# Prefix sum of a head as three rounded products, three weight slots in the heads, and a new order of the first transfers

## The chip, the cores and the metric

The kernel runs on the 8 cores of one Trainium2 chip. Every core runs the same program on its own inputs. The metric is the time of the slowest core in microseconds (us) of device time. The profile is one execution, and its rows are of the slowest core (core 3) where nothing else is said.

## What is computed

One inference step of a one-layer encoder, float32 throughout, cut here to what matters:

```
u = rmsnorm(x);  xr, gr, xm, zm, pi, pf, ga, gb = split(u @ w_in)
A = scan of a gated recurrence over conv4(xr), times gelu(gr), @ w_branch_a
B = 8 heads: k, q from silu(conv4(xm)); v from xm
    state C = sum over keys of weight * v k^T;  h = (scores v + q C) / normaliser
    times sigmoid(zm), @ w_branch_b
x  = x + (sigmoid(ga) A + sigmoid(gb) B) @ w_out
y  = rmsnorm(x + relu(rmsnorm(x) @ w_mlp_up)^2 @ w_mlp_down)
```

The first seven cores take a prefix of the 1024 positions each and return 148 positions of their own. The eighth core takes the 64 positions of the second sequence.

## The kernel before

**Layout and precision.** Activations lie transposed, 128 features on the partitions and 1024 positions (columns) along a row. A weight chunk is 128 x 1024 numbers, 512 KB. Products over all 1024 columns ("long" products, helper `long_product`, L531) take each factor as a rounded part (`fp32r`) plus the rest of it (`hi` and `lo`) and add three products: hi hi, hi lo, lo hi. ScalarE (ACT) makes the rounded part with a copy (`w_hi_part`, `c_hi`), VectorE (DVE) the rest with a subtraction (`w_lo_part`, `c_lo`). Products over the own 148 columns (`own_product`, L547) use plain float32, which the profile shows as two matmul instructions each.

**Weights.** SyncE (SP) loads the chunks in the order of `load_order`, through a ring of 5 slots (`w_raw`) up to the tail and 25 slots in the tail. Before a transfer SP waits until the chunk held by the slot is used: for a chunk that is split this is the moment when its low part is made (`lo_ok`), for others the end of its product (`used`).

**Order.** The program is written out by hand, one instruction stream for each engine, with semaphores between them. Its stages:
- *First stage* (L598 to L611 on TensorE, PE). The product of the first block `xr 0` and the gate rows go k tile by k tile as the tiles of x arrive. Each x tile is scaled and rounded on ACT (`u_part`), its rest is made on DVE (`u_low`). The first two weight chunks come in pieces: two k tiles, two, four. ACT itself issues the DMA of the 4 KB of gains and of the first piece of both chunks (L859 to L861), SP issues the x tiles with the second and third pieces after tiles 1 and 3. ACT makes the high part of the first piece ahead of x tile 0 (L886, L887).
- *Recurrence* (n = 0 to 7, L625). PE does `long_block(n+1)`, the two products of the pair weights of block n (L647 or L655) and three own products. `long_block(a)` writes PSUM banks 0 and 1 and waits until DVE has taken the block before out of them (`long_out`, semaphore `a_out`). The products of a pair wait for `rec_lo`: DVE's low part of the convolved block (`rec_low_parts`), after ACT's high part (`rec_hi_parts`). On DVE the order within n is `long_out(n+1)`, taps of the convolution, gate operations, `rec_low_parts(n+1)`, `w_lo_part` of the next long chunk, the rest of the gates, the scan. For n = 0, DVE also runs 16 tiny operations on the decay rate (`rate_steps`, L1358 to L1361) and two sets of gate rows (`row_step`, `rows_step`) pass between the engines.
- *Heads* (h = 0 to 7, L703). PE: values of the own keys (L720), transposes of x (L731, banks 4 to 7), keys (L531), queries (L745), one long block (0 < h < 7), transposes of the keys (L755), scores (L760), one more long block (h < 7), the **prefix sum** (L772), an own product as filler, transpose of the sum (L778), another filler, the sum times the value weights (L784), end state (L789), numerators (L796 to L800), and for h < 4 two own products (`wpa`). The prefix sum is seven plain products of 128 x 257: weighted keys `k_pre` (DVE, L1464) and transposed x with a column of ones `xt` (copied from PSUM by ACT, L1070).
- *Tail*: own products only (`wpb`, `wout`, `up`, `down`), L810 to L834.

Of the kernel before, what the change touches and what calls it, by code (L numbers as in the profile page):

```python
# [25 lines left out]
P = 128  # L26
# [6 lines left out]
DK = 128  # L33
# [140 lines left out]
PAIR_SLOT = TAIL_SLOTS  # L174


def slot_of(i):
# [5 lines left out]
    return (len(RING) + j) % SLOTS if j < SLOTS else j  # L183
# [18 lines left out]
def build(nc, x_t, small_d, limits_d, w_d, c0_d, rows_d, y_d, conv_d, hlast_d, c_d, m_d):  # L202
# [13 lines left out]
    warm = sb("warm", [P, 1])  # L216
    w_raw = sb("w_raw", [P, SLOTS, CHUNK])
# [60 lines left out]
    with ExitStack() as st:  # L278
# [19 lines left out]
        xv_lo = sb_in(st, "xv_lo", [P, 2, OWN_KC * P], F32R)  # L298
        kf = sb_in(st, "kf", [P, COLS])
# [5 lines left out]
        xt = sb_in(st, "xt", [P, STATE_KC, VW])  # L305
# [6 lines left out]
        k_pre = sb_in(st, "k_pre", [P, STATE_KC, DK])  # L312
# [49 lines left out]
    v_one = sem("ml_v_ones")  # L362
    wv_in = [sem(f"value_weights_in{j}") for j in range(2)]
# [61 lines left out]
    def _(sp):  # L425
        def weights(i):
# [84 lines left out]
    def _(pe):  # L511
# [191 lines left out]
        for h in range(HEADS):  # L703
# [38 lines left out]
            pe.wait_ge(v_out, 3 * h + 2)  # L742
# [10 lines left out]
            pe.wait_ge(k_out, h + 1)  # L753
# [14 lines left out]
            pe.wait_ge(kt_out, 2 * h + 2)  # L768
            pe.wait_ge(v_out, 3 * h + 3)
            pe.wait_ge(v_one, 2)  # L770
            for c in range(STATE_KC):
                mm = nc.tensor.matmul(ps[:, 5, 0:VW], k_pre[:, c, :], xt[:, c, :], start=(c == 0), stop=(c == STATE_KC - 1))  # L772
            mm.then_inc(state_mm, 1)

            filler(h, 0)
            pe.wait_ge(g_out, h + 1)
            for b in range(2):
                mm = nc.tensor.transpose(ps[:, 6, b * P:(b + 1) * P], g_sb[:, b * P:(b + 1) * P], small[:, S_ID:S_ID + P])  # L778
            mm.then_inc(gt_mm, 1)
            filler(h, 1)  # L780
            pe.wait_ge(gt_out, h + 1)
            pe.wait_ge(wv_in[h % 2], 16 * (h // 2) + 16)
            for b in range(2):
                mm = nc.tensor.matmul(ps[:, 5, 0:DV], g_t[:, b, :], w_v[:, h % 2, b * DV:(b + 1) * DV], start=(b == 0),  # L784
                                      stop=(b == 1))
            mm.then_inc(c_mm, 1)
            pe.wait_ge(sw_ok, h + 1)
            for c in range(OWN_KC):
                mm = nc.tensor.matmul(ps[:, 4, 0:VW], k_end[:, c, :], vo[:, c, :], start=(c == 0), stop=(c == OWN_KC - 1))  # L789
            mm.then_inc(end_mm, 1)  # L790
# [49 lines left out]
    def _(act):  # L840
# [44 lines left out]

        first_hi(0)  # L886
        u_part(0)  # L887
# [23 lines left out]
        w_hi_part(("xr", 1))  # L911
        act.wait_ge(c_dve, 1)
# [89 lines left out]
        for n in range(KB):  # L1002
            if n == 0:
                for k in range(2):
                    row_step(k)
            w_hi_part(a_name(n + 3))
            if n + 1 < KB:
                rg_tap0(n + 1)
            else:
                x_in_parts(0)  # L1010

# [5 lines left out]
            a(g_i[:], long_c, ACT.Sigmoid, i_ok, bias=rg(n, 6))  # L1017
            act.wait_ge(r_ok, n + 1)
# [13 lines left out]
            if n + 1 < KB:  # L1032
                rec_hi_parts(n + 1)
            else:
# [4 lines left out]
            if n == 0:  # L1039
                row_step(3)  # L1040
# [19 lines left out]
        for h in range(HEADS):  # L1060
# [23 lines left out]
            if more:  # L1084
                x_in_parts(2 * h + 2)
                w_hi_part(("kqv", h + 1))
# [48 lines left out]
    def _(dve):  # L1135
# [67 lines left out]
        first_lo(0)  # L1203
        dve.wait_ge(gain_in, 16)
        u_low(0)
        u_low(1)
# [135 lines left out]
        for n in range(KB):  # L1342
# [12 lines left out]
            if n == 0:  # L1355
                dve.wait_ge(gate_sum, 1)
                tt(r_f[:], r_F[:], rstd[0:G_ROWS], ALU.mult, gate_rows)
                dve.wait_ge(c_act, 1)  # L1358
                for k in range(1, C_STEPS):
                    dve.wait_ge(c_dve, k)  # L1360
                    rate_steps[k]().then_inc(c_dve, 1)  # L1361
# [14 lines left out]
            if n + 1 < KB:  # L1376
                own_scaled(n + 1)
                rec_low_parts(n + 1)
# [47 lines left out]
        V.memset(xt[:, :, DV:], 1.0).then_inc(v_one, 1)  # L1426
        V.memset(vo[:, :, DV:], 1.0).then_inc(v_one, 1)
        w_lo_part(("xm", 3))
        long_out(KB + 2, ml(2, 5, TAIL))
# [11 lines left out]
        for h in range(HEADS):  # L1441
            more, r = h + 1 < HEADS, rb[:, h % 2, :]

            dve.wait_ge(rb_in[h % 2], 16 * (h // 2) + 16)
# [19 lines left out]
            tt(k_pre[:], keys[:, 0:STATE_KC, :], weight(E_PRE, STATE_KC), ALU.mult, kt_out)  # L1464
# [8 lines left out]
            tt(qn[:], s_w[:, 0, :], s_w[:, 1, :], ALU.add, qn_ok)  # L1473

# [225 lines left out]
```

## Time and profile before

| | us |
|---|---|
| median of 3 runs (719.04 to 719.16) | 719.1 |
| the profiled execution's own time | 718.65 |
| its span on the slowest core (core 3) | 716.8 |
| spans of the 8 cores | 710.7 to 716.8 |
| TensorE busy / VectorE / ScalarE, core 3 | 698.3 / 413.7 / 297.5 |
| end of the first stage on PE, core 3 | 33.1 |
| mean granted TensorE clock, 8 cores | 0.988 to 0.996 |
| largest waits of PE, core 3: start / block 1 (L655) / end / keys of head 0 | 5.5 / 2.1 / 1.1 / 0.5 |

How to read it: a row of the timeline gives start, duration, engine, line, operation, tiles written and read, and in brackets the idle time of the engine just before it with what ended it. L842, L1139 and L1142 are helpers of ACT and DVE, so the tile names tell which step a row is. A matmul's duration includes its way through the array, so the spacing of starts, not the duration, is what one costs. PEclk is the granted clock of TensorE as a share of 2.4 GHz; 0.50 is 1.2 GHz.

### The profile page before, as it was taken

Reading aid. Unit: us, or ns where it says so; the run is one execution under the profiler, and the core shown is the slowest. Engines: PE = TensorE matmul, PEld = TensorE weight load, DVE = VectorE, ACT = ScalarE, POOL = GpSimd, SP = SyncE. Lnnn points to the kernel's source line nnn. Section 1 sums busy time; section 2 is a strip of 40 time slices with the busy share of each in tenths; the row PEclk is TensorE's granted clock in tenths of the full one; section 3 lists DMA queues with packets and bytes.
Section 4 is the critical chain, followed back from the end, with each engine's and each line's share of the span. In section 5 each row is a group of like instructions: output and inputs, shape, how many; then the busy total and the mean of one; then the engine's idle time right before and its main releaser. Section 6 shows DMA issues by size and latency. Waiting matters only on the chain.

```text
span 716.8 us, 10388 instructions; the slowest of 8 cores (710.7 to 716.8 us)
## 1 busy us (share of the span) xinstructions
PE 698.3 (97%) x4265; PEld 631.7 (88%) x4265; DVE 413.7 (58%) x624; ACT 297.5 (42%) x406; POOL 17.6 (2%) x37
## 2 busy tenths in 40 slices
PE   6999899999999999999999999999999999999994
PEld 5887788888888898988989888898999999999994
DVE  3978999878879855738557385775723122110112
ACT  5837977767885542334423343352410121110001
POOL 0000000000010000000000000000100000000000
PEclk8999999999999999999999999999999999999998
DMA  8633433334323160521615206050477999999001
GB/s 256 203 129 125 125 103 89 112 102 132 119 69 119 46 165 34 133 91 52 163 35 128 90 16 160 16 131 31 140 229 216 338 341 310 348 323 331 2 1 35
DMA packets 31567, 100.14 MB, mean 140 GB/s; under 512 B 4056, under 2 KB 6640, under 8 KB 31520
## 3 DMA queue, kind: packets, MB, share of 16 engines
q1 hardware_dynamic: 29040, 94.32, 42.2%
q0 software_dynamic: 1648, 4.66, 2.9%
q8 instruction: 34, 0.56, 0.3%
q10 hardware_dynamic: 832, 0.49, 0.2%
q14 instruction: 13, 0.11, 0.1%
HBM read 97.75 MB, written 1.71 MB: 139 GB/s over the span
## 4 chain that ended last, share of the span: by engine, by line
PE 88%; ACT 2%; DVE 2%; issue 1%; DVEq 0%; ACTq 0%
PE ps L531 38%; PE ps L547 37%; PE ps L772 3%; PE ps L731 2%; PE ps L720 2%; PE ps L796 1%; PE ps L755 1%; PE ps L789 1%; PE ps L784 1%; PE ps L745 1%; PE ps L760 1%; PE ps L798 1%; DVE xc L1139 1%; DVE pre L1142 0%; ACT L842 0%
## 5 line engine op out<-in xcount | busy, mean ns | idle before, releaser
L531 PE MATMUL ps<-u,w_hi 128*128 128x512 f32 x736 | 199.4, 393 | 0.2
L531 PEld LDWEIGHTS ps<-u,w_hi 128*128 128x128 f32 x736 | 136.7, 188 | 29.2 <-issue 1.8
L531 PE MATMUL ps<-u,w_lo 128*128 128x512 f32 x368 | 113.4, 389 | 0.0
L547 PEld LDWEIGHTS ps<-u_own,w_raw 128*128 128x128 f32 x640 | 83.3, 190 | 1.7 <-issue 0.5
L547 PE MATMUL ps<-u_own,w_raw 128*128 128x148 f32 x640 | 84.6, 289 | 0.0
L531 PEld LDWEIGHTS ps<-u,w_lo 128*128 128x128 f32 x368 | 69.1, 188 | 14.8
L1139 DVE SCALAR_TENSOR_TENSOR conv<-xm_raw,small,conv 128x1024 f32<-128x1024 f32 x48 | 61.6, 1284 | 4.6 <-ACT conv L842 1.0
L1142 DVE TENSOR_TENSOR xm_raw<-ps,rstd 128x1024 f32<-128x1024 f32 x16 | 19.6, 1225 | 67.2 <-PE ps L531 51.5
L842 ACT ACTIVATE conv<-xm_raw,small 128x1024 f32<-128x1024 f32 x16 | 19.9, 1243 | 83.6 <-DVE xm_raw L1142 83.6
L1142 DVE TENSOR_TENSOR w_lo<-w_raw,w_hi 128x1024 fp32r<-128x1024 f32 (+2 forms) x34 | 35.1, 1031 | 13.5 <-ACT w_hi L842 13.5
L842 ACT ACTIVATE w_hi<-w_raw 128x1024 fp32r<-128x1024 f32 (+2 forms) x37 | 31.9, 867 | 19.7 <-PE ps L531 12.9
L1142 DVE TENSOR_TENSOR hid<-t_act,ps 128x148 f32<-128x148 f32 x32 | 9.9, 308 | 52.3 <-ACT t_act L842 52.3
L1142 DVE TENSOR_TENSOR t_two<-ps,r 128x148 f32<-128x148 f32 x8 | 2.5, 312 | 55.2 <-PE ps L547 55.2
L1139 DVE SCALAR_TENSOR_TENSOR xc<-pre,small,xc 128x1024 f32<-128x1024 f32 x24 | 30.7, 1280 | 5.9 <-ACT xc L842 4.3
L842 ACT ACTIVATE t_act<-ps 128x148 f32<-128x148 f32 x32 | 9.4, 294 | 54.6 <-PE ps L547 54.6
L842 ACT ACTIVATE pre<-conv 128x1024 f32<-128x1024 f32 x16 | 16.9, 1059 | 34.6 <-DVE conv L1139 34.6
L842 ACT ACTIVATE sq<-x 128x148 f32<-128x148 f32 x16 | 5.1, 318 | 59.1 <-DVE x L1142 59.1
L547 PE MATMUL ps<-xg,tail_p 128*128 128x148 f32 x208 | 26.5, 289 | 0.0
L547 PEld LDWEIGHTS ps<-xg,tail_p 128*128 128x128 f32 x208 | 26.3, 190 | 0.0
L842 ACT ACT_TABLE_LOAD x20 | 25.7, 1283 | 0.4
L772 PE MATMUL ps<-xt,k_pre 128*128 128x257 f32 x112 | 25.6, 379 | 0.0
L547 PE MATMUL ps<-hid,tail_p 128*128 128x148 f32 x192 | 24.3, 289 | 0.0
(246 smaller groups left out, 1183.3 us busy)
## 6 DMA issues: line engine op xcount, KB each, us to landing
w_raw<-in_w SPq DMA_DIRECT2D x91, 512.0 KB, 5.2
tail_p<-in_w SPq DMA_DIRECT2D x36, 512.0 KB, 16.2
tail_u<-in_w SPq DMA_DIRECT2D x16, 512.0 KB, 15.4
tail_s<-in_w SPq DMA_DIRECT2D x16, 512.0 KB, 14.8
x_raw<-in_x_t SPq DMA_DIRECT2D x8, 512.0 KB, 10.0
w_raw<-in_w SPq DMA_DIRECT2D x10, 256.0 KB, 3.4
w_v<-in_w SPq DMA_DIRECT2D x8, 256.0 KB, 4.2
rb<-out_rows POOLq DMA_DIRECT2D x8, 223.0 KB, 4.0
```

What stands on the lines that cost most here:

```text
L531: mm = nc.tensor.matmul(ps[:, bank + half, :], wp, xp[:, half * HALF:(half + 1) * HALF], start=(k == 0 and t == 0), stop=(k == len(pairs) ...
L547: mm = nc.tensor.matmul(out, w[:, k * P:(k + 1) * P], x(k), start=(first and k == 0), stop=(last and k == KB - 1))
L720: mm = nc.tensor.matmul(ps[:, 3, c * DV:(c + 1) * DV], l, r, start=(b == 0 and t == 0), stop=(b == 1 and t == 2))
L731: mm = nc.tensor.transpose(ps[:, 4 + c // 2, at:at + P], xm_raw[:, b, TAIL + c * P:TAIL + (c + 1) * P], small[:, S_ID:S_ID + P])
L745: mm = nc.tensor.matmul(ps[:, 4, 0:Q_COLS], wp, xp[:, COLS - Q_COLS:], start=(b == 0 and t == 0), stop=(b == 1 and t == 2))
L755: mm = nc.tensor.transpose(long_b[:, c * P:(c + 1) * P], kf[:, c * P:(c + 1) * P], small[:, S_ID:S_ID + P])
L760: mm = nc.tensor.matmul(ps[:, 4, Q_COLS + c * OWN:Q_COLS + (1 + c) * OWN], kf[:, (OWN_K0 + c) * P:(OWN_K0 + c + 1) * P], qs[:], start=True ...
L772: mm = nc.tensor.matmul(ps[:, 5, 0:VW], k_pre[:, c, :], xt[:, c, :], start=(c == 0), stop=(c == STATE_KC - 1))
L784: mm = nc.tensor.matmul(ps[:, 5, 0:DV], g_t[:, b, :], w_v[:, h % 2, b * DV:(b + 1) * DV], start=(b == 0), stop=(b == 1))
L842: nc.scalar.activation(out, in_, f, **kw).then_inc(inc, 1)
L1139: V.scalar_tensor_tensor(out, in0, scalar, in1, op0, op1).then_inc(inc, 1)
L1142: V.tensor_tensor(out, in0, in1, op).then_inc(inc, 1)
```

## The change

1. **Prefix sum.** `xt` and `k_pre` become rounded (`fp32r`) tiles. DVE adds `xt_low` in two parts for each head (128 x 1024 and 128 x 768: PSUM minus `xt`), and `kp_lo` (128 x 896). The weighted keys go to a tile `kp` that lies on the keys `kf` (so DVE waits for the scores), ACT copies it to `k_pre`, DVE subtracts. PE does 21 rounded products of 258 columns for the 7 plain ones of 257. The queries (L745) now wait for the first `xt_low`, since they write the same PSUM bank. In the last head the order of fillers and small products changes.
2. **Ring.** From chunk `xm 3` on, the ring has 3 slots, and `xt_lo` lies on the other two. The tail's first chunks move by two slots.
3. **First transfers.** SP issues x tile 0, the gains, the first pieces, x tile 1, the second pieces; ACT issues none. ACT and DVE treat x tile 0 before the first pieces. The small constants are loaded before chunks 5 and 2.
4. **Around n = 0.** The 16 rate steps move ahead of the reciprocal of the norm (L1225). `rec_hi_parts(1)` and `rec_low_parts(1)` move forward, `w_hi_part(a_name(3))` moves from the head of ACT's n = 0 to behind its square root, the tap copy goes ahead of two row steps.

The diff, cut to its core:

```
@@ ring
+HEAD_SLOTS = 3
+HEAD_RING0 = RING.index(AT["xm", 3])
...
-        return RING.index(i) % SLOTS
+        r = RING.index(i) - HEAD_RING0
+        return RING.index(i) % SLOTS if r < 0 else r % HEAD_SLOTS
...
@@ SP
         for j in range(KB):
             sp.dma_start(x_raw[:, j, :], x_t[j]).then_inc(x_in[j], 16)
-            if j in (1, 3):
+            if j == 0:
+                sp.dma_start(small[:, S_GAIN:S_GAIN + KB], small_d[:, S_GAIN:S_GAIN + KB]).then_inc(gain_in, 16)
+            if j in (0, 1, 3):
                 for i in range(2):
-                    piece(sp, j // 2 + 1, i)
-        for i in (3, 4, 5, 2):
+                    piece(sp, (j + 1) // 2, i)
+        for i in (3, 4):
             weights(i)
...
+        for i in (5, 2):
+            weights(i)
@@ PE
-            pe.wait_ge(v_out, 3 * h + 2)
+            pe.wait_ge(xt_lo_ok, 2 * h + 1)
...
+            def prefix_sum():
+                pe.wait_ge(kt_out, 3 * h + 3)
+                pe.wait_ge(xt_lo_ok, 2 * h + 2)
+                pe.wait_ge(v_one, 4)
+                for c in range(STATE_KC):
+                    k, x = (k_pre[:, c, :], kp_lo[:, c, :]), (xt[:, c, :], xt_lo[:, c, :])
+                    for t, (kp, xp) in enumerate(terms(k, x)):
+                        mm = nc.tensor.matmul(ps[:, 5, 0:XW], kp, xp, start=(c == 0 and t == 0),
+                                              stop=(c == STATE_KC - 1 and t == 2))
+                mm.then_inc(state_mm, 1)
...
+            if h + 1 < HEADS:
+                prefix_sum()
+                filler(h, 0)
+                transpose_sum()
+                filler(h, 1)
+                times_value_weights()
+                end_products()
+            else:
+                pe.wait_ge(kt_out, 3 * h + 2)
+                filler(h, 0)
+                prefix_sum()
+                filler(h, 1)
+                transpose_sum()
+                end_products()
+                times_value_weights()
@@ ACT
-        act.dma_start(small[:, S_GAIN:S_GAIN + KB], small_d[:, S_GAIN:S_GAIN + KB]).then_inc(gain_in, 16)
-        for i in range(2):
-            piece(act, 0, i)
...
+        u_part(0)
         first_hi(0)
-        u_part(0)
...
-            if n == 0:
-                for k in range(2):
-                    row_step(k)
-            w_hi_part(a_name(n + 3))
+            if n:
+                w_hi_part(a_name(n + 3))
             if n + 1 < KB:
                 rg_tap0(n + 1)
...
+            if n == 0:
+                for k in range(2):
+                    row_step(k)
...
             a(g_i[:], long_c, ACT.Sigmoid, i_ok, bias=rg(n, 6))
+            if n == 0:
+                rec_hi_parts(1)
...
             a(g_th[:], g_th[:], ACT.Sqrt, gain_ok, scale=-1.0)
             if n == 0:
+                w_hi_part(a_name(3))
                 row_step(3)
...
+            act.wait_ge(kt_out, 3 * h + 1)
+            if h:
+                act.wait_ge(state_mm, h)
+            a(k_pre[:], kp[:], ACT.Copy, k_out)
@@ DVE
-        first_lo(0)
         dve.wait_ge(gain_in, 16)
         u_low(0)
+        first_lo(0)
...
-        w_lo_part(("xr", 1))
         dve.wait_ge(small_in, 32)
         rate_steps[0]().then_inc(c_dve, 1)
+        w_lo_part(("xr", 1))
+        dve.wait_ge(c_act, 1)
+        for k in range(1, C_STEPS):
+            dve.wait_ge(c_dve, k)
+            rate_steps[k]().then_inc(c_dve, 1)
...
+            if n == 0:
+                rec_low_parts(1)
...
+        def xt_low(h, part):
+            c0, c1, bank = ((0, 4, 4), (4, STATE_KC, 6))[part]
+            dve.wait_ge(v_out, 3 * h + part + 2)
+            if h:
+                dve.wait_ge(state_mm, h)
+            out_x = flat(bank, 2).rearrange("p (c v) -> p c v", v=DV)[:, 0:c1 - c0, :]
+            tt(xt_lo[:, c0:c1, 0:DV], out_x, xt[:, c0:c1, 0:DV].bitcast(F32), ALU.subtract, xt_lo_ok)
+        xt_low(0, 0)
         w_lo_part(("xm", 3))
+        xt_low(0, 1)
...
+            if h:
+                xt_low(h, 0)
+                xt_low(h, 1)
...
-            tt(k_pre[:], keys[:, 0:STATE_KC, :], weight(E_PRE, STATE_KC), ALU.mult, kt_out)
+            dve.wait_ge(s_mm, h + 1)
+            tt(kp[:], keys[:, 0:STATE_KC, :], weight(E_PRE, STATE_KC), ALU.mult, kt_out)
...
+            dve.wait_ge(k_out, 2 * h + 2)
+            dve.wait_ge(kt_out, 3 * h + 1)
+            tt(kp_lo[:], kp[:], k_pre[:].bitcast(F32), ALU.subtract, kt_out)
```

## Rows read from the trace of the kernel before

**Rows 1.** PE's waits, core 3: total us, times, longest
```profile
PE ps L576 <- DVE u L1139: 5.5, 1, 5.5
```

**Rows 2.** Windows, core 3, PE alone: us, busy, granted clock, DMA share, GB/s
```profile
76.00:77.00 1.00, 1.00 (x4) 0.50 0.57 168
```

**Rows 3.** The same two views on core 7
```profile
PE ps L576 <- DVE u L1139: 3.8, 2, 3.3
...
74.00:76.00 2.00, 2.00 (x13) 1.00 0.79 236
```

**Rows 4.** Timeline of ACT and PE, start and first stage
```profile
10.54 0.42 ACT L842 ACTIVATE w_hi<-w_raw 128x256 fp32r<-128x256 f32 x1 [0.83 <-DMA w_raw<-in_w]
...
12.58 1.19 PE L576 MATMUL ps<-u,w_hi 128*128 128x512 f32 x2 [5.47 <-DVE u L1139]
...
33.14 4.19 PE L547 MATMUL ps<-u_own,w_raw 128*128 128x148 f32 x32
```

**Rows 5.** DMA issued from 0.7 to 1.1 us: KB each, us to landing
```profile
x_raw<-in_x_t SPq DMA_DIRECT2D x1, 512.0 KB, 5.7
```

**Rows 6.** Timeline of DVE: low part of the last x tile
```profile
27.09 1.28 DVE L1139 SCALAR_TENSOR_TENSOR u<-x_raw,small,u 128x1024 fp32r<-128x1024 f32 x1
```

**Rows 7.** Timeline of ACT, n = 0
```profile
59.32 1.15 ACT L842 ACTIVATE r_f<-r_f,small 8x1024 f32<-8x1024 f32 x1
...
66.02 1.15 ACT L842 ACTIVATE g_th<-g_r,c 128x1024 f32<-128x1024 f32 x1
...
74.39 1.06 ACT L842 ACTIVATE g_th<-g_th 128x1024 f32<-128x1024 f32 x1
```

**Rows 8.** Timeline of DVE, n = 0 and n = 1
```profile
59.07 1.17 DVE L1166 SCALAR_TENSOR_TENSOR c<-c 128x8 f32<-128x8 f32 x6
...
62.72 2.69 DVE L1139 SCALAR_TENSOR_TENSOR xc<-pre,small,xc 128x1024 f32<-128x1024 f32 x2 [0.34 <-ACT xc L842]
...
74.25 1.22 DVE L1142 TENSOR_TENSOR w_lo<-w_raw,w_hi 128x1024 fp32r<-128x1024 f32 x1
...
79.81 1.22 DVE L1142 TENSOR_TENSOR pre<-ps,rstd 128x1024 f32<-128x1024 f32 x1
...
92.54 1.21 DVE L1142 TENSOR_TENSOR rx_lo<-xc,rx_hi 128x1024 fp32r<-128x1024 f32 x1
```

**Rows 9.** Timeline of PE: the pair's products of n = 1 and n = 2
```profile
74.39 0.73 PE L531 MATMUL ps<-rx_hi,pair_hi 128*128 128x512 f32 x2 [2.05 <-DVE rx_lo L1142]
...
95.79 0.63 PE L531 MATMUL ps<-rx_hi,pair_hi 128*128 128x512 f32 x2
...
98.57 6.20 PE L547 MATMUL ps<-u_own,w_raw 128*128 128x148 f32 x48
```

**Rows 10.** Timeline of PE, head 0
```profile
224.06 0.28 PE L720 MATMUL ps<-w_hi,xv_hi 128*128 128x256 f32 x1
...
225.49 1.69 PE L731 MATMUL ps<-small,xm_raw 128*128 128x128 f32 x14
...
232.40 1.18 PE L531 MATMUL ps<-u,w_hi 128*128 128x512 f32 x4
...
243.40 3.21 PE L772 MATMUL ps<-xt,k_pre 128*128 128x257 f32 x14
246.45 2.17 PE L547 MATMUL ps<-u_own,w_raw 128*128 128x148 f32 x16
```

**Rows 11.** Timeline of DVE and ACT, head 0
```profile
243.66 1.23 DVE L1142 TENSOR_TENSOR xm_raw<-ps,rstd 128x1024 f32<-128x1024 f32 x1 [1.81 <-issue]
...
246.65 0.39 ACT L842 ACTIVATE g_sb<-ps 128x257 f32<-128x257 f32 x1
```

**Rows 12.** Timeline of DVE and PE, end of head 5, start of head 6
```profile
477.26 0.31 DVE L1139 SCALAR_TENSOR_TENSOR rec<-nd,rb 128x148 f32<-128x148 f32 x1
...
479.66 0.23 PE L745 MATMUL ps<-xc_hi,w_hi 128*128 128x148 f32 x1
479.95 0.65 DVE L1139 SCALAR_TENSOR_TENSOR e_w<-rb,ecol,small 128x148 f32<-128x148 f32 x2
```

More of the change, by code:

```diff
@@ L216, in build @@
     warm = sb("warm", [P, 1])
+    with ExitStack() as st:
+        sb_in(st, "head_slots", [P, HEAD_SLOTS, CHUNK])
+        xt_lo = sb_in(st, "xt_lo", [P, STATE_KC, XW], F32R)
     w_raw = sb("w_raw", [P, SLOTS, CHUNK])
@@ L298, in build @@
         xv_lo = sb_in(st, "xv_lo", [P, 2, OWN_KC * P], F32R)
+        with ExitStack() as st2:
+            kp_lo = sb_in(st2, "kp_lo", [P, STATE_KC, DK], F32R)
+        with ExitStack() as st2:
+            kp = sb_in(st2, "kp", [P, STATE_KC, DK])
         kf = sb_in(st, "kf", [P, COLS])
@@ L311, in build @@
         qn = sb_in(st, "qn", [P, OWN])
-        k_pre = sb_in(st, "k_pre", [P, STATE_KC, DK])
+        k_pre = sb_in(st, "k_pre", [P, STATE_KC, DK], F32R)
         k_end = sb_in(st, "k_end", [P, OWN_KC, DK])
@@ L766, in _ @@
                 branch_b(TAIL0 + 1)
[L768 to L789, printed above, removed]
@@ new lines, in transpose_sum, with times_value_weights @@
+            def transpose_sum():
+                pe.wait_ge(g_out, h + 1)
+                for b in range(2):
+                    mm = nc.tensor.transpose(ps[:, 6, b * P:(b + 1) * P], g_sb[:, b * P:(b + 1) * P],
+                                             small[:, S_ID:S_ID + P])
+                mm.then_inc(gt_mm, 1)
+            def times_value_weights():
+                pe.wait_ge(gt_out, h + 1)
+                pe.wait_ge(wv_in[h % 2], 16 * (h // 2) + 16)
+                for b in range(2):
+                    mm = nc.tensor.matmul(ps[:, 5, 0:DV], g_t[:, b, :], w_v[:, h % 2, b * DV:(b + 1) * DV],
+                                          start=(b == 0), stop=(b == 1))
+                mm.then_inc(c_mm, 1)
@@ new lines, in end_products @@
+            def end_products():
+                pe.wait_ge(sw_ok, h + 1)
+                for c in range(OWN_KC):
+                    mm = nc.tensor.matmul(ps[:, 4, 0:VW], k_end[:, c, :], vo[:, c, :], start=(c == 0),
+                                          stop=(c == OWN_KC - 1))
+                mm.then_inc(end_mm, 1)
+            if h + 1 < HEADS:
[13 more added lines that the diff above has]
+                times_value_weights()
@@ L911, in _ @@
         w_hi_part(("xr", 1))
+        act.wait_ge(small_in, 32)
         act.wait_ge(c_dve, 1)
@@ L1085, in _ @@
                 x_in_parts(2 * h + 2)
+            act.wait_ge(kt_out, 3 * h + 1)
+            if h:
+                act.wait_ge(state_mm, h)
+            a(k_pre[:], kp[:], ACT.Copy, k_out)
+            if more:
                 w_hi_part(("kqv", h + 1))
@@ L1357, in _ @@
                 tt(r_f[:], r_F[:], rstd[0:G_ROWS], ALU.mult, gate_rows)
[L1358 to L1361, printed above, removed]
             rows_step(0)
@@ L1377, in _ @@
                 own_scaled(n + 1)
-                rec_low_parts(n + 1)
+                if n:
+                    rec_low_parts(n + 1)
             else:
@@ L1425, in _ @@
         dve.wait_ge(hout_ok, 2 * KB)
-        V.memset(xt[:, :, DV:], 1.0).then_inc(v_one, 1)
+        ones_of = lambda n: ones[:, 0:STATE_KC * n].rearrange("p (c v) -> p c v", v=n)
+        tt(xt[:, :, DV:VW], ones_of(1), ones_of(1), ALU.mult, v_one)
+        tt(xt[:, :, VW:], ones_of(1), ones_of(1), ALU.subtract, v_one)
         V.memset(vo[:, :, DV:], 1.0).then_inc(v_one, 1)
+        for slot in range(HEAD_SLOTS, SLOTS):
+            name = ORDER[max(i for i in RING if SLOT[i] == slot)]
+            if name in SPLIT:
+                dve.wait_ge(lo_ok, split_done(name))
+            else:
+                dve.wait_ge(used, used_by(*name))
+        tt(xt_lo[:, :, DV:], ones_of(XW - DV), ones_of(XW - DV), ALU.subtract, v_one)
+        def xt_low(h, part):
[6 more added lines that the diff above has]
+        xt_low(0, 0)
         w_lo_part(("xm", 3))
+        xt_low(0, 1)
         long_out(KB + 2, ml(2, 5, TAIL))
```

23 lines of the change are left out of this document (14 added, 9 removed).

## The prediction

> **What bounds it now.** I read the page first: TensorE (PE) is busy for 698.3 of 716.8 us, so the time is PE's own work plus its few waits, and an engine beside it matters only where PE comes to wait for it. The view of PE's waits then names those: 5.5 us at the start [rows 1], 2.05 for `rx_lo` of block 1 [rows 9], 0.5 for the keys of head 0, 1.1 near the end. The windows show what follows a wait: the granted clock is 0.50 (1.2 GHz) from about 75.6 to 79.0, after the wait for `rx_lo` [rows 2], which costs half of 3.4 us, 1.7, on top. Core 7 had a wait of 3.3 at the start and one of 2.1 there and kept 1.00 [rows 3]. So a wait of some 2 us may cost 1.7 more, or nothing. The timelines give the rest: how early DVE and ACT are at each point where PE needs them. About 0.2% (1.4 us) is what a measurement of this kernel can tell from no change.
>
> **First transfers.** PE starts at 12.58 and ends the first stage at 33.14 [rows 4]. ACT begins with the two first pieces, of which the second is ready only at 10.54, though x tile 0 landed 5.7 after its issue at 0.75, at 6.45 [rows 4, 5]. With x tile 0 first and the gains just behind it, I put ACT's start at 6.5, its two halves at 1.3, the pieces at 0.85, DVE 0.6 behind: PE starts near 9.1 instead of 12.58. That is not kept in full, since ACT and DVE feed PE tile by tile and tiles 2 to 7 carry the same bytes before them as now. Following the same chain of copies from the landing of tile 3 (near 13.8, worked out from the view of DMA issues) DVE ends the low part of tile 7 at 25.7 instead of 28.4 [rows 6]; PE then has one k tile left plus what it is behind, and ends at 29.0 to 29.4. Gain **3.9**, between 2.7 (the tile 7 difference alone) and 4.1. The three DMAs that move to SP delay its later issues by about 1.3 us, beside transfers already queued; the constants arrive earlier and are needed at about 31. The 16 rate steps, 0.2 each [rows 8], 3.1 together, fall into DVE's idle time of 5.2 before the reciprocal; about 0.8 is left, so they cost nothing. If that cover were gone, each us would delay the convolution of block 0.
>
> **Around n = 0.** Times here are in the trace's own time; all lies 3.9 earlier. ACT's second row step ends at 60.47 [rows 7], DVE's row step follows to 61.7, then three taps and a row step, which took from 62.72 to 67.7 [rows 8], now end at 66.7. ACT's `rx_hi` ends at 67.7, DVE's `rx_lo` at 69.0. PE wants it at 72.34 (74.39 less 2.05 [rows 9]). So that wait goes, and its slow clock: 2.05 + 1.7 = 3.75. But what is late next? ACT's tanh starts at 67.7 instead of 66.02; from it to the end of the square root took 9.4 [rows 7], less 1.4 for `pair_hi` and `rx_hi`, which now lie ahead: 75.7. Only then comes the high part of `xr 3`, 76.7. DVE waits for it with the rest of the gates, the scan and `long_out(2)` queued behind: from the low part at 74.25 to the end of `long_out(2)` at 81.0 it took 6.8 [rows 8], now from 76.75 to 83.5. PE does the pair in 2.78 and three own products in 6.05 [rows 4, 9] and stands at `long_block(3)` at 81.2: a **new wait of 2.35** for `a_out`. DVE then works without a break from `long_out(2)` at 79.81 to `rx_lo` at 93.75 [rows 8], now from 82.3 to 96.25. PE's long block takes 10.9 (11.0 between two starts [rows 10]), 83.55 to 94.5: a **second wait of 1.75**. If the clock falls after the first, the second shrinks by as much. PE starts the pair of n = 2 at 96.3 instead of 95.79: the moved steps are a **loss of 0.5**, not a gain of 3.75. From n = 3 on PE's period of 19.7 is longer than DVE's and the lead is regained.
>
> **Prefix sum.** 14 matmuls of 257 columns now take 3.05 (243.40 to 246.45), 0.218 each; twelve rounded ones of 256 columns took 1.43 (224.06 to 225.49), 0.119 each [rows 10]. 21 x 0.1195 = 2.51, so 0.54 saved a head, **4.3** in eight. The Trainium skill (TensorE: Matmul & The Clock Gate, "Back-to-back issue gap") gives the columns divided by 2.4 GHz plus 2.5 ns; an estimate by it is 110 ns each, 0.74 a head, and the sum would be 1.6 lower. The rows of this case, each matmul with its own weight load, decide for 0.119.
>
> **DVE in the heads.** It gets 1.2 + 0.9 for `xt_low` and 1.0 for `kp_lo` (by the widths and the 1.22 for 1024 columns [rows 8]), ACT 0.95 for `k_pre`. In head 0 DVE works without a break up to its wait of 1.81 before `long_out(KB+3)` [rows 11]. Added before it: 2.1, small constants 0.3, `kp_lo` 1.0, a wait for ACT's copy 0.6: 4.0, less 1.8: 2.3 late. ACT's copy of the sum (`g_sb`), queued behind that block's tap, moves from 246.65 [rows 11] to 249.0 and ends at 249.4; PE, after the sum and one filler of 2.0, is there at 248.0: 1.4 of wait, and 0.4 more behind it for `cst`. **1.8 lost**. In heads 1 to 4 DVE's idle time before `long_out` (2.3 each) covers the 1.3 added, and the two `wpa` products (4.0) lie between the numerators and the queries. Nothing is lost. In heads 5 to 7 these products are missing. DVE's five operations of the normaliser run from 477.26 to 479.95 and PE stands at its queries at 479.66 [rows 12]. Now the queries wait for `xt_low`, which is queued behind those five. With the 0.54 saved, DVE ends them at 479.4, `xt_low` at 480.65; PE is there at 479.1: **1.5 of wait** in heads 5 and 6. In head 7 DVE has one subtraction less ahead, though a copy of ACT (the high part of the convolved block) sets its pace: 1.05. Together **4.05**. The reordering in head 7 costs at most 0.1.
>
> **Ring.** A chunk alone lands 3.5 after its issue in the heads. The closest case is `xm 2h+4`, whose slot comes free with the low part of `kqv`, 5.4 before ACT wants it: covered. The tail has two chunks fewer ahead when it starts, against a lead of 9 us: 0.
>
> **Sum.** 718.65 - 3.9 + 0.5 - 4.3 + 1.8 + 4.05 = 716.8 for the profiled execution. Its median is 0.45 above it: **717.2**.
>
> **Rivals.**
> (a) *The small waits are hidden*: DVE and ACT prove a little earlier in the heads and only the waits around n = 0 remain: 717.2 - 5.85 = 711.4. For it: the margins are 1 to 1.5 us. Against: the queue orders are fixed in the program. Chance 0.15. With the waits of n = 0 gone too (2.35 + 1.75 and the rest), 707: 0.07.
> (b) *Slower: the clock falls after the new waits.* There are four or five of 1.05 to 1.75 us that no second wait absorbs; each fall costs 1.7, as the one at 76 did, and the slowest of eight cores counts. From two falls on core after core the result is 720.6, with four 724. For it: six of eight cores fell after the 2.05. Against: none did after 0.5, and core 7 not after 3.3 [rows 3]. Chance 0.25. The same page of the Trainium skill ("HAM oscillation") lets the clock fall only after idle stretches longer than any that I forecast; by that this rival would be nil and the sum stays; rows 2 disagree with it.
> (c) *The start does not come forward*: the gains or tile 0 land no earlier than the pieces did, or another core, whose start was already early, sets the time: 3.9 is lost, 721.1. Chance 0.08.
>
> **Numbers.** Forecast 0.45, its own range 714.0 to 719.0 (start 1.2 less, waits 0.5 off each). Faster by over 0.2% (below 717.7): 0.28 of the forecast's 0.45, all of (a): 0.50. Slower (above 720.5): two thirds of (b), most of (c): 0.24. Within: 0.26. The range 710.5 to 722.5 leaves out 707 and the top of (b).
>
> **What would show it.** Prefix sum: 21 matmuls in 2.5. First stage ending near 29 on core 3, the wait at the start 2 instead of 5.5. No wait of PE for `rx_lo` of block 1, but one of 2.35 for `pre` (L1142) just after, and 1.75 for `rx_lo` of block 2. `g_sb` in head 0: 1.4. Waits for `xt_lo` of 1.5, 1.5 and 1.05 at the queries of heads 5 to 7, none in 1 to 4. The granted clock after each. The forecast is wrong if PE shows no wait for `xt_lo`, or new ones for weights.

## The result and the profile after

The changed kernel is **slower**: ratio to the kernel before 1.0035, 95% interval 1.0020 to 1.0049, so 2.5 us more, about 721.5. Forecast was 717.2 with 0.24 for slower; the time lies inside the range of 710.5 to 722.5. The profiled execution took 722.04, the longest of the four behind the ratio (720.99 to 722.04), against 718.65 before, so profile against profile says 3.4. Executions in which cores of a die ran at a lower clock throughout are left out of every ratio below, and where a run has little else (`e_n0fix`, `u_n0`, `u_n0_again`) only its other cores are read.

The slowest core is now core 0. Its waits, in the view of PE's waits (total us, times, longest):

```profile
PE ps L765 <- DVE xt_lo L1198: 3.7, 3, 1.4
PE ps L596 <- DVE u L1195: 3.2, 2, 2.4
PE ps L551 <- DVE pre L1198: 2.5, 1, 2.5
PE ps L804 <- ACT g_sb L891: 1.5, 1, 1.5
PE ps L551 <- DVE rx_lo L1198: 1.5, 1, 1.5
PE ps L885 <- ACT sq L891: 1.1, 1, 1.1
```

Every wait that the prediction named is there: `xt_lo` at the queries of heads 5 to 7, `pre`, `g_sb` of head 0, `rx_lo` of block 2 (that of block 1, [rows 9], is gone). So is one of its two signs of being wrong, a new wait for weights: 0.7 on core 6 (see "Ring" below). The timeline of PE on core 0 gives the start, the end of the first stage and the last matmuls; they answer to [rows 4], where the stage ended at 33.14.

```profile
7.66 0.71 PE L596 MATMUL ps<-u,w_hi 128*128 128x512 f32 x2
...
15.97 1.19 PE L596 MATMUL ps<-u,w_hi 128*128 128x512 f32 x2 [2.38 <-DVE u L1195]
...
31.21 1.04 PE L567 MATMUL ps<-u_own,w_raw 128*128 128x148 f32 x7
...
709.34 0.52 PE L885 MATMUL ps<-sq,ones 128*128 128x148 f32 x2 [1.11 <-ACT sq L891]
```

Before, core 3's last pair of matmuls stands at

```profile
708.05 0.52 PE L836 MATMUL ps<-sq,ones 128*128 128x148 f32 x2 [1.11 <-ACT sq L842]
```

This cuts the span into three parts, used for every run below: **start** (to the end of the first stage), **middle** (from there to the end of the last matmul) and **tail** (from there to the end of the span).

| slowest core | start | middle | tail | span |
|---|---|---|---|---|
| before, core 3 | 33.1 | 675.4 | 8.3 | 716.8 |
| after, core 0 | 31.2 | 678.6 | 10.4 | 720.2 |
| forecast change | -3.9 | +2.05 | 0 | |
| measured change | -1.9 | +3.2 | +2.1 | |

The three misses, 2.0, 1.15 and 2.1, are the difference between the 716.8 of the sum and the 722.04. They are read from one execution of each kernel, and 0.9 of them is what this execution lies above the mean of the other three, 721.1. The tail was in no term. The output stores show it; first core 3 before, from the view of DMA (issues with KB and us to landing), then core 3 after:

```profile
out_y<-y_out ACTq DMA_DIRECT2D x1, 222.0 KB, 3.6
out_y<-y_out SPq DMA_DIRECT2D x1, 222.0 KB, 4.4
out_y<-y_out SPq DMA_DIRECT2D x1, 148.0 KB, 3.1
```

```profile
out_y<-y_out ACTq DMA_DIRECT2D x1, 222.0 KB, 5.6
out_y<-y_out SPq DMA_DIRECT2D x1, 222.0 KB, 6.4
out_y<-y_out SPq DMA_DIRECT2D x1, 148.0 KB, 3.7
```

The same bytes take some 2 us longer. The view of cores says when the others end:

```profile
core 0: 720.2 us, clock 0.992
core 1: 718.1 us, clock 0.992
core 2: 718.6 us, clock 0.994
core 3: 718.9 us, clock 0.995
```

Before, the last matmuls of the eight cores were spread over 5.3 us; now over 1.6.

### The profile page after: what moved, and what is told of

Its sections match the earlier page's. It is cut to its first block, busy times and chain, and to the rows that moved or that the text cites. A ratio compares the mean times of both kernels' runs of the same rounds, so it can differ in the third digit from the quotient of the medians.

```text
span 720.2 us, 10574 instructions; the slowest of 8 cores (717.0 to 720.2 us)
## 1 busy us (share of the span) xinstructions
PE 694.5 (96%) x4321; PEld 629.1 (87%) x4321; DVE 438.1 (61%) x650; ACT 305.0 (42%) x414; POOL 17.6 (2%) x37
## 4 chain that ended last, share of the span: by engine, by line
PE 78%; DVE 10%; ACT 3%; issue 2%; DVEq 0%; ACTq 0%
PE ps L567 35%; PE ps L551 33%; PE ps L796 2%; DVE xc L1195 1%; DVE conv L1195 1%; PE ps L740 1%; PE ps L751 1%; PE ps L775 1%; PE ps L813 1%; PE ps L821 1%; DVE xt_lo L1198 1%; PE ps L765 1%; PE ps L845 1%; DVE xc_lo L1195 1%; DVE w_lo L1198 1%
## 5 line engine op out<-in xcount | busy, mean ns | idle before, releaser
L551 PEld LDWEIGHTS ps<-u,w_hi 128*128 128x128 f32 x736 | 136.7, 188 | 31.9 <-issue 4.5
L891 ACT ACTIVATE w_hi<-w_raw 128x1024 fp32r<-128x1024 f32 (+2 forms) x37 | 31.9, 866 | 9.5 <-PE ps L551 7.9
L567 PE MATMUL ps<-hid,tail_p 128*128 128x148 f32 x224 | 28.5, 289 | 0.0
L567 PEld LDWEIGHTS ps<-hid,tail_p 128*128 128x128 f32 x224 | 28.3, 190 | 0.0
L891 ACT ACT_TABLE_LOAD x20 | 25.7, 1283 | 0.4
L567 PE MATMUL ps<-xg,tail_p 128*128 128x148 f32 x192 | 24.3, 289 | 0.0
L567 PEld LDWEIGHTS ps<-xg,tail_p 128*128 128x128 f32 x192 | 24.2, 190 | 0.0
```

The costliest lines, as they stand in the source:

```text
L551: mm = nc.tensor.matmul(ps[:, bank + half, :], wp, xp[:, half * HALF:(half + 1) * HALF], start=(k == 0 and t == 0), stop=(k == len(pairs) ...
L567: mm = nc.tensor.matmul(out, w[:, k * P:(k + 1) * P], x(k), start=(first and k == 0), stop=(last and k == KB - 1))
L891: nc.scalar.activation(out, in_, f, **kw).then_inc(inc, 1)
```

## The experiments

**The three parts alone.** `e_start` is the kernel before with only the new order of the first transfers and copies; `e_n0` has only the part about the first gate step; `e_prefix` only the prefix sum and the ring.

```
e_start:  SP: x 0, gains, pieces 0, x 1, pieces 1, ...   ACT: u_part(0) ahead of first_hi(0)
e_n0:     rate steps early; rec_hi_parts(1), rec_low_parts(1) forward; w_hi_part(a_name(3)) behind Sqrt
e_prefix: xt_lo, kp_lo, k_pre rounded; 21 matmuls; HEAD_SLOTS = 3
```

> Only the first part of the change: SyncE issues x tile 0, the gains, the first pieces, x tile 1 and so on, and ScalarE and VectorE split x tile 0 ahead of the pieces; the rest is the kernel before. Theory A (read from the two traces): the tiles from 1 on land 1 to 2 us later than before, so the first stage ends at 30 to 31.2 on every core instead of between 29.2 and 33.1; the slowest core's last matmul comes 1.9 us earlier, but all cores then finish closer together and their y stores take up to 2 us longer: a profiled execution of 718 to 719.5. Rival B (the prediction's term): the first stage ends 3.9 us earlier on the slowest core, 714.8.

> Only the part about the first gate step: rate steps early, the parts of pair block 1 forward, the weight split behind the square root, the small table ahead of two weight chunks. Theory A: the wait for rx_lo of block 1 goes, the waits for pre (2.4) and rx_lo of block 2 (1.5) come, one clock fall remains on most cores: the last matmul +0.5 on the slowest core, ends as spread out as before, so 719.2 by the profile (ratio 1.0007). Rival B: the clock doesn't fall after the two short waits, then 716 to 717. Rival C: the fall is worse here, above 721.

> Only the prefix sum as three rounded products and the ring of 3 slots. Theory A (head by head from the trace of the changed kernel): -4.4 from the products themselves, against them the waits and their restarts in heads 0, 5, 6 and 7, together +2.6: 721.3 (ratio 1.0037). Rival B (the prediction's terms, waits without a restart cost): +1.55, 720.2. Rival C (the difference lies in the start and the end of the changed kernel, not here): 718.7 or less.

Measured: `e_start` 0.9979 (0.9969 to 0.9989), -1.5 us; `e_n0` 1.0009 (0.9999 to 1.0019), +0.65; `e_prefix` 1.0034 (1.0022 to 1.0046), +2.45. The profiled execution of `e_start`, 717.5, lies a little below theory A's 718 and 2.7 above rival B. `e_n0` came as theory A said. For `e_prefix` the ratio alone doesn't part theory A (1.0037) from rival B (1.0022); the stretches below do. The slowing lies in the prefix sum's part, which the prediction had put at -4.3 + 1.8 + 4.05 = +1.55. Their sum is 1.6, the whole measures 2.5: the intervals are nearly 1 us wide on either side, so this gap is not shown to be real.

By stretches, `e_start` has a middle of 673.9 to 674.1 on cores 1 to 4 and 6, and 675.6 to 675.7 on cores 0, 5 and 7, which differ by the fall of the clock after `rx_lo`. `e_n0` has 676.0 to 676.1 on all eight: +0.5 against the 675.5 of the kernel before with the fall, as forecast, and over 2 against a core without. `e_prefix` has 676.5 without the fall (cores 1 and 4) and 678.1 with it (2, 3 and 6), 2.7 more than the kernel before either way (675.5 with the fall, 673.8 without), and 678.7 to 679.2 on cores 7, 0 and 5: these three have a wait that no run with the old ring shows, core 0 at 301 us:

```profile
300.99 2.25 PE L563 MATMUL ps<-own,w_raw 128*128 128x148 f32 x16 [0.72 <-DMA w_raw<-in_w]
```

It came on one to three cores in eight of the twelve kernels with 3 slots, of 0.2 to 0.7, on none in the five with 5 slots. A wait of 0.7 made the middle 1.0 longer. Cores 7 and 5 are the slowest of `e_prefix`, so part of its +2.45 is the ring's; no run parts the two, as the ring was shortened to make room for `xt_lo`.

**The parts taken back.** `u_start` is the changed kernel with the old start, `u_n0` and `u_n0_again` with the old gate step.

> The changed kernel with the start of the kernel before (ScalarE issues the gains and the first pieces, pieces before x tile 0). Theory A (the start brings the slowest core forward by 2 to 3 us, but half of it is given back when all cores end together): 1 us more than the changed kernel, 722.3 (ratio 1.0045), first stages ending between 29 and 33 and tails of 7.5 to 8.5 us on the slowest core. Rival B (the parts add up: this part alone gave -1.5): 723. Rival C (the new start costs): under 721.

> The changed kernel with the first gate step of the kernel before. Theory A (that part costs 0.5 us where the clock fell before, 2.1 where it did not): first stage end to last matmul 676.5 on cores without a clock fall, 678.1 to 678.7 on those with one, instead of 678.7 on all; time 0.5 to 1 us less than the changed kernel, 720.7. Rival B (it gains when combined with the earlier start): 722 or more.

> The changed kernel with the first gate step of the kernel before, once more. Theory A (on the undisturbed cores of the first run the stretch from the first stage's end to the last matmul was 676.6 to 678.4 instead of 678.7): 0.5 to 1.5 us less than the changed kernel, 720.2 (ratio 1.0015 to 1.003). Rival B: no difference, 1.0035.

`u_start`: 1.0043 (1.0024 to 1.0062), which is the two other parts' 0.65 + 2.45 = 3.1. By that the new start is worth 0.6 in this company and 1.5 alone, but the first figure is the difference of two ratios and uncertain by some 1.7 either way, so the two may as well be equal. The traces show two things that would make it worth less here. One is the middle: the profile of `e_start` has a clock that stayed up around 72 us on five of eight cores, that of the kernel before on two; beside the new gate step that prize is gone, for the middle is 678.6 to 678.7 on seven cores of the changed kernel in any case. The other is the tail, below. The undo of the gate step has no ratio in either run. The cores that can be read show the middle: 676.6 and 676.7 on cores 2 and 3 of `u_n0`, 678.3 to 678.4 on cores 6 and 7 of both, against 678.7. So the gate step costs 0.3 where the clock had fallen and 2.0 where it had not. Its price is not one number.

**The weight split of `xr 3`.** `e_n0fix` puts it into ScalarE's gap ahead of `pair_hi`:

```
 a(g_i[:], long_c, ACT.Sigmoid, ...)
 if n == 0:
+    w_hi_part(a_name(3))
     rec_hi_parts(1)
...
 a(g_th[:], g_th[:], ACT.Sqrt, ...)
-    w_hi_part(a_name(3))
```

> The changed kernel with ScalarE's split of the weights for the third long product moved from behind the square root of block 0 into ScalarE's idle 1.74 us ahead of pair_hi. Theory A: g_i*g_th and the scan on VectorE start 2.1 us earlier, the wait for pre shrinks from 2.4 to 0.3 us, the wait for rx_lo of block 2 (1.5) and the clock fall go with it: 3.8 to 4 us less than the changed kernel on each core, about 718.1. Rival B: the slack is taken by another wait (a DMA of weights or ScalarE's later conversions), gain under 1.5 us: above 720.5.

There is one execution to compare, 718.3, and cores 6 and 7 of the profiled one. On core 7, the waits:

```profile
PE ps L551 <- DVE rx_lo L1198: 1.5, 1, 1.5
...
PE ps L551 <- DVE pre L1198: 0.4, 1, 0.4
```

The wait for `pre` went from 2.5 to 0.4, but `rx_lo` of block 2 kept its 1.5, and the middle is 676.6: 2.1 gained, half of theory A. PE's wait moved with DVE: DVE works without a break from `pre` to `rx_lo`, so both come 2.1 earlier and the distance stays. Theory A had treated the second wait as a consequence of the first; it is DVE's own length in block 1. What does follow the first wait is the clock. In the changed kernel, cores 0, 2, 3 and 5 show both waits and a granted clock of 1.00 from 76 to 96 us; core 1 waits 2.44 once, and then

```profile
80.00:84.00 4.00, 3.61 (x11) 2.88 (x12) 3.77 (x6) 3.44 (x4) 0.00 (x0) 0.68 0.73 207
84.00:86.00 2.00, 2.00 (x9) 1.59 (x8) 2.00 (x3) 1.98 (x2) 0.00 (x0) 0.79 0.00 0
86.00:88.00 2.00, 2.00 (x10) 1.66 (x9) 2.00 (x3) 1.90 (x3) 0.00 (x0) 1.00 0.00 0
```

(windows of core 1: us, busy time of PE, its weight loads, DVE, ACT and POOL, then the granted clock.) Its second wait is absent, and its middle is 678.6 like theirs.

**The heads.** `e_heads` is the changed kernel with two reorderings:

```
 DVE, end of head h:
+    xt_low(h + 1, 0); xt_low(h + 1, 1)
     (the five operations of the normaliser)
 ACT, head 0:
-    x_in_parts(3)
     a(g_sb[:], ps[:, 5, 0:VW], ACT.Copy, g_out)
+    x_in_parts(3)
```

> The changed kernel, with VectorE's two xt_lo subtractions of the next head ahead of the five normaliser operations, and in head 0 ScalarE's copy of the prefix sum ahead of x_in_parts(3). Theory A: the three waits of the queries for xt_lo (3.7 us, with their restarts 5) go and the wait for g_sb (1.5) goes: first stage end to last matmul 678.7 minus 6.5, 672.2; time 6 to 6.5 us less than the changed kernel, 715.2. Rival B: the values' conversions on ScalarE come last anyway, or the normaliser's delay moves the numerators or the gates: half of it or less, above 718.

0.9967 (0.9946 to 0.9989), median 715.5. That this is near theory A's 715.2 is luck: by the ratios the gain is 4.9, and the middle fell by 4.6 to 674.1, not by 6.5. The waits of core 3:

```profile
PE ps L551 <- DVE pre L1201: 2.4, 1, 2.4
PE ps L847 <- DVE cst L1198: 1.4, 1, 1.4
```

The `xt_lo` waits are gone, and so is the one for `g_sb`, but in its place PE waits 1.36 for `cst`. In the timeline of DVE, head 0, it is seen why:

```profile
246.21 4.07 DVE L1198 SCALAR_TENSOR_TENSOR conv<-xm_raw,small,conv 128x1024 f32<-128x1024 f32 x3
250.20 0.42 DVE L1201 TENSOR_TENSOR xv_lo<-xm_raw,xv_hi 128x256 fp32r<-128x256 f32 x1
250.53 0.21 DVE L1198 SCALAR_TENSOR_TENSOR cst<-c,rb,g_sb 128x1 f32<-128x1 f32 x1
```

The start state stands behind three taps that run without a gap. Copying the sum earlier on ScalarE only moved the wait to the engine that was late all along: the stretch from the prefix sum of head 0 to head 1 took 16.3 as in the changed kernel. The whole 4.6 comes from the two subtractions, 1.7 in head 5, 1.65 in head 6 and 1.2 in head 7.

**The output stores.** `b_nostores` and `a_nostores` are the two kernels without two of their three output stores (tiles 0 to 4 of `y` are not stored).

> The kernel before without two of its three output stores (the first 2 and the middle 3 of 8 output tiles are not stored; the last 3 are). With its cores ending 5 us apart, theory A (the stores of cores that end together slow each other) gives it 1 to 1.5 us less than before, 717 (ratio 0.998); the time from TensorE's last matmul to the end of the span goes from 7 to 9.5 us to 6 to 7. Rival B (the end is set by something else than the stores' bytes): no difference between this kernel and before.

> The changed kernel without the same two of its three output stores. Theory A: 2.5 to 3.5 us less than the changed kernel, 718.5 to 719 (ratio 1.000 to 1.001 to before), with 6.5 to 7.5 us from the last matmul to the end of the span instead of 9.4 to 10.3: the difference between changed and before shrinks by about 1.5 us against that of the pair with stores. Rival B: the same gap of 2.5 us between the two kernels as with stores, and a tail of 9 us or more.

0.9984 (0.9929 to 1.0039; two executions) and 0.9999 (0.9979 to 1.0019). The gap between the kernels shrinks from 2.5 us to 1.1 with wide intervals; the tails, which are read from one execution each, are clearer: 6.2 to 6.7 and 6.0 to 7.6, where with all stores they were 6.9 to 9.4 and 8.4 to 10.4. So the stores are part of the tail's length in both kernels; who slows whom is a second question.

Which cores are in each other's way shows when the tails in the profiles of the twelve kernels that have a ratio and all their stores are sorted by how far apart the cores 0 and 1, 2 and 3, 4 and 5, 6 and 7 end their last matmuls:

| distance of the two cores | pairs | mean tail (range) |
|---|---|---|
| 2.6 us or more | 15 | 7.2 (6.7 to 7.8) |
| 1.6 to 2.5 | 7 | 7.8 (7.4 to 8.1) |
| 0.8 to 1.5 | 14 | 8.6 (7.8 to 10.2) |
| 0.7 or less | 12 | 9.5 (9.0 to 10.0) |

The first and the last class don't overlap. Paired otherwise (0 with 3, 1 with 2 and so on) the means are 7.5, 8.3, 8.2 and 8.7 with ranges that do. The kernel before shows it too: its cores 6 and 7 ended the first stage 1.9 apart, but only core 6 had the fall of the clock, so their last matmuls came 0.3 apart, and their tails are 9.4, where its other six have 6.9 to 8.3. The distance isn't all of it: core 0 of the changed kernel, 1.3 from core 1, has the longest tail of all, 10.4, and the classes of its distance and of that of core 3 before (2.3) differ by 0.8, not by 2.1. The rates agree. Below, GB/s in 40 slices, first `u_start` on core 7, from 709 to 719 us, whose neighbour ended 3.8 earlier, then the changed kernel on core 3, from 709 to 722 us, 0.4 from its neighbour:

```profile
GB/s 0 0 0 0 0 0 0 0 0 0 0 0 0 0 0 0 0 0 0 0 0 0 45 277 242 296 298 339 317 305 258 45 35 0 0 0 0 0 0 0
```

```profile
GB/s 0 0 0 0 0 0 0 0 2 242 228 297 200 109 102 129 128 126 98 98 89 15 2 0 0 0 0 0 0 0 0 0 0 0 0 0 0 0 0 0
```

That two neighbours share their memory's bandwidth is what the Trainium skill says (HBM Reference, "Specifications (TRN2)"); an estimate by its per-core share has the stores of both still run at 358 GB/s each, and here they show 90 to 130. The measurement decides: stores of both together are slower than one core's alone.

The same pairs go with the spread before. In each, one core ended its first stage at 29.2 to 30.8 and its neighbour 1.9 to 2.8 later or earlier; in the changed kernel the distance is 0.2 to 1.3. With the old order one core of a pair lost the start, and this put the pair's ends apart. This is read from the traces; no kernel here moves one core of a pair alone, so it was not tried by itself.

**Where the later landings come from.** `e_actstart` is the changed kernel with ScalarE issuing the gains and the first two pieces again.

```
 SP: -  gains; pieces 0 behind x 0
 ACT: + act.dma_start(gains); for i in range(2): piece(act, 0, i)
```

> The changed kernel, but ScalarE issues the gains and the first two pieces, as in the kernel before, in parallel with SyncE. Theory A (one queue of 12 issues carries the bytes slower than two): x tile 7 lands at 21 instead of 23 us, the first stage ends up to 1 us earlier on the slowest core. Rival B (the later landing comes from all cores' transfers colliding, whatever the queue): tiles land as in the changed kernel, 22.7 to 23.2. In both the whole differs from the changed kernel by less than 1.5 us.

1.0022 (1.0002 to 1.0042), median 719.4: 0.9 below the changed kernel by the ratios, inside their intervals. By the traces x tile 7 lands at 22.0 on the average of the eight cores, against 22.9 in the changed kernel and 21.4 before. But the changed kernel's is the latest of its kind: `e_start`, `e_heads`, `e_all` and `a_nostores`, with the same single queue, average 22.1 to 22.4, and `e_all_act` below 21.9 against the 22.1 of `e_all`. So one queue costs 0.2 to 0.8 us of the landings, between theory A's 2 and rival B's nothing. The latest first stage ended at 30.5, within what the same four kernels with the single queue gave (30.0 to 30.8), and `e_all_act` has 31.7. The pairs' ends lay 0.9 to 1.7 apart and the tails were 7.3 to 8.6.

**All repairs.** `e_all` adds three edits to `e_heads`: the weight split as in `e_n0fix`; VectorE's third row step of block 1 behind the low parts of block 2; and in head 0 the start state between the second and the third tap. `e_all_act` has `e_actstart`'s start besides.

```
 DVE, n == 1:   rows_step(2)  moved behind rec_low_parts(2)
 DVE, head 0:   x_lo(3, lambda step: start_state() if step == 1 else None)
```

> The changed kernel with all repairs: the third long product's weight split early, the row step of block 1 behind the parts of block 2, VectorE's xt_lo ahead of the normaliser, head 0's copy of the prefix sum ahead of x_in_parts(3), and head 0's start state between the taps of the next head. Theory A: every wait named goes: 678.7 minus 2.1 (pre), 1.8 (rx_lo of block 2), 4.6 (as with the heads' repair alone), 1.4 (cst of head 0): 668.8 from the first stage's end to the last matmul, so 710.5 to 711.5 (ratio 0.990). Rival B: VectorE is full in these stretches and one of the waits comes back elsewhere: 713 or more.

> The same, with the gains and the first two pieces issued by ScalarE again. Theory A (two queues carry the tiles 1 us faster, but the slowest core's first stage ends within 0.5 us of the other version's): 0 to 0.5 us less than the kernel with all repairs. Rival B: the first pieces on a second queue delay x tile 0 as in the kernel before, 1 us or more slower.

0.9895 (0.9875 to 0.9914), median 710.3, and 0.9887 (0.9865 to 0.9909), 709.8: both beat the kernel before by about 1%, and their intervals overlap. The middle of `e_all` is 669.2 to 669.5 on seven cores, 0.4 to 0.7 above theory A's, and 670.0 on core 1, which waits 0.5 for weights. The waits left on core 3 of `e_all`:

```profile
PE ps L596 <- DVE u L1198: 2.5, 2, 1.9
PE ps L885 <- ACT sq L891: 1.1, 1, 1.1
PE ps L589 <- POOL eps_c L494: 1.0, 1, 1.0
PE ps L775 <- ACT kf L891: 0.5, 1, 0.5
PE ps L551 <- DVE pre L1201: 0.4, 1, 0.4
PE ps L551 <- DVE rx_lo L1201: 0.3, 1, 0.3
PE ps L813 <- ACT g_t L891: 0.2, 1, 0.2
```

**The repaired parts alone.** `n_rep` is `e_n0` and `p_rep` is `e_prefix` with the repairs that belong to each.

> The kernel before with only the part about the first gate step, repaired (weight split for the third long product early, row step of block 1 behind the parts of block 2). Theory A: the waits of 2.0 to 2.4 us and the fall of the clock are gone on all cores: 675.5 minus 3.2, 672.3, on every core; time 715.5 to 716.5 (ratio 0.996). Rival B: the clock falls all the same: 674 and 717.5.

> The kernel before with only the prefix sum as rounded products and the ring of 3 slots, repaired in the heads (xt_lo ahead of the normaliser operations, head 0's copy and start state forward). Theory A: the products' own gain of 8 times 0.55 and nothing against it, also the old small wait: 675.5 minus 4.4 from first stage's end to last matmul, 671 with the fall of the clock and 669.5 without; time 714.5 (ratio 0.994). Rival B: the repairs only undo the waits that the change brought in part: 717 or more.

`n_rep` 0.9970 (0.9957 to 0.9983), middle 672.7 to 672.9 on all eight cores; `p_rep` 0.9948 (0.9925 to 0.9971; three executions), middle 670.4 without the fall of the clock and 671.9 to 672.5 with it. From the 675.5 of before that is -2.7 and -3.5, together 669.3: what `e_all` shows. Theory A had 672.3 and 671. The products alone give 8 times 0.55 = 4.4, of which `p_rep` lacks 0.9. By the starts of each head's value products and prefix sum, 0.5 of it is lost in head 0 (0.2 of that a wait for `g_t`), nothing in heads 1 to 6, and the rest behind the values of head 7, where the change reorders the fillers.

## Why the prediction was wrong, step by step

- **Direction.** The sum came out at -1.9 net, the chip at +2.5 to +3.4. The prediction had two of the three parts as losses itself (+1.55 and +0.5) and paid for them with the start's 3.9; that term gave 1.5 alone (`e_start`) and 1.9 on the slowest core, and the losses came out 1.15 larger. No rival took place as described: (a) did not, since none of the small waits was hidden; (b) did not, since the clock fell nowhere in the heads (it fell at the start of core 0, where no rival had it); and (c) came nearest: another core now sets the time, as it said, core 0, whose first stage ended at 29.4 before and at 31.2 after. But (c) put the whole loss of 3.9 there; half of it was, and the rest of the miss lay in the tail and the heads.
- **"First transfers", the 3.9: mis-sized, half of it.** The profiled slowest core gained 1.9; over the profiles the latest first stage ended at 31.9 to 34.5 with the old start (before, `e_n0`, `e_prefix`, `u_start`, `n_rep`, `p_rep`, `b_nostores`) and at 30.0 to 31.2 with the new one (after, `e_start`, `e_heads`, `e_all`, `a_nostores`), 2.5 less on average. I followed the chain of copies of core 3 from its old landings, and took it that the tiles from 2 on would land as before. They land up to 2 us later, 0.2 to 0.8 of it from the single queue. So DVE ended the low part of tile 7 at 27.0 on core 0, not at 25.7. PE was then to need 3.3 to 3.7; seven cores needed 3.0 to 3.1, core 0 needed 4.2, and that is the clock. First DVE of core 0, then the windows of PE on core 0 and on core 3:

```profile
25.73 1.28 DVE L1195 SCALAR_TENSOR_TENSOR u<-x_raw,small,u 128x1024 fp32r<-128x1024 f32 x1
```

```profile
16.00:17.00 1.00, 1.00 (x3) 0.50 0.95 311
```

```profile
16.00:17.00 1.00, 1.00 (x6) 1.00 0.96 334
```

  After the wait of 2.38 shown above the granted clock of core 0 was 0.50 from about 15.8 to 19.2; the other seven cores stayed at 1.00 in their first stages and ended them at 29.6 to 30.3. This is what made core 0 the last. The prediction read only the fall at 75.6, but core 3 before also ran its start at 0.50, from about 10.7 to 17.6: from its first product with x to the end of the stage it took 20.6, the four cores without such a fall 19.0. So its lateness was in part a slow clock, and in part the lost start, and its gain was larger than what the change gives.
- **"Sum": a term was missing, the end.** The prediction wrote of a core's PE time as if the stores behind it were constant. They took 2.1 more on the slowest core. That the evened start is the reason is read from the pairs, not tried by itself, and by the classes of the table it accounts for some 0.8 of the 2.1; the rest stays open. As an error in kind it is the larger one: a gain of the slowest core at the start was counted once, and the cost of all cores arriving together not at all.
- **"Around n = 0": right.** Forecast +0.5 with waits of 2.35 and 1.75; measured +0.5 with 2.45 and 1.5, and on the cores with a fall the second wait was absorbed, as it said. Whether the clock falls stays open: it fell after 2.44 on core 1 and not after 2.45 on core 3. The Trainium skill (TensorE: Matmul & The Clock Gate, "HAM oscillation") has it fall only after longer gaps than these, and the windows of core 1 disagree.
- **"Prefix sum": right.** The 21 matmuls took 2.50 (forecast 2.51): 241.12 to 243.62 on core 3. The formula behind the 110 ns stands in the Trainium skill (TensorE: Matmul & The Clock Gate, "Back-to-back issue gap") for an isolated matmul; in this stream, with a weight load before each, the spacing is 0.119 us.

```profile
241.12 0.28 PE L796 MATMUL ps<-xt,k_pre 128*128 128x258 f32 x1
...
243.50 0.28 PE L796 MATMUL ps<-xt,kp_lo 128*128 128x258 f32 x1
243.62 0.79 PE L567 MATMUL ps<-u_own,w_raw 128*128 128x148 f32 x5
```

- **"DVE in the heads": right in mechanism, 1.1 too small.** `xt_lo` 1.4, 1.4 and 0.9 at the queries against 1.5, 1.5 and 1.05; `g_sb` 1.5 against 1.4. Yet the middle lost 7.1 in heads 0, 5, 6 and 7, not 1.8 + 4.05 = 5.85: 2.1 in head 0, 1.7 each in heads 5 and 6, and 1.6 in head 7, of which 0.35 is there without the wait too (`e_heads`) and goes to the reordering, forecast as at most 0.1. And a wait costs more than its idle time. From the first value product of heads 5 and 6 to the prefix sum it takes 1.67 more, with 1.39 of wait:

```profile
479.48 0.34 PE L765 MATMUL ps<-xc_hi,w_hi 128*128 128x148 f32 x1 [1.39 <-DVE xt_lo L1198]
479.66 0.28 PE L765 MATMUL ps<-xc_lo,w_hi 128*128 128x148 f32 x1
479.77 0.28 PE L765 MATMUL ps<-xc_hi,w_lo 128*128 128x148 f32 x1
```

  Of the 0.28 on top, 0.11 is the first matmul: it takes 0.18 to the next one, where before the change it took 0.07. The other 0.17 lies before its start.
- **"Ring": 0 forecast, 0 to 1.0 measured.** In the changed kernel one core, 6, waits 0.7 and has a middle of 679.6 instead of 678.6; it isn't the slowest. In `e_prefix` such waits are on its two slowest cores. In all these kernels it is an own product that waits for its chunk; the prediction had checked `xm 2h+4` as the closest case.

## What to carry to other kernels

Price the end of all cores, not of one: when a change lets a late core catch up with its neighbour, look at what both do at the same moment afterwards. A faster product whose operands take two more passes through another engine is worth what that engine can hide; here the products gave 4.4 us, their operands lost 7.1 in four heads, and a reordering of two subtractions gave 4.6 back. When a wait is repaired, read which engine has no gap before it: the next wait will be there.

## What the runs showed of the hardware

- Neighbouring cores (0 and 1, 2 and 3, 4 and 5, 6 and 7) slow each other's output stores: 592 KB leave one core at 240 to 340 GB/s when its neighbour is 3.8 us away, and at 90 to 130 for most of the time when it is 0.4 us away. The tail is 7.2 us on average where the two end 2.6 us or more apart, 9.5 where 0.7 or less. This goes by the pairs of twelve profiles; no kernel moved one core alone.
- With the same program and the same wait of 2.4 us the granted clock fell on cores 1, 4, 6 and 7 and stayed at 1.00 on cores 0, 2, 3 and 5. After waits of 1.4 to 1.5 us in the heads it fell on none. It also fell in the first stage of core 0, during a wait of 2.38 us, and PE needed 4.2 instead of 3.0 to 3.1 us behind the last low part.
- Rounded matmuls with a weight load each are spaced by 0.119 us at 258 columns and by 0.11 at 148.
